# The own rows' decays on GpSimd, and an earlier condition for the next decay rows, in a gated DeltaNet layer

### What is the reference?

```python
gc = jnp.cumsum(_to_chunks(g, n), axis=-1)
decay = jnp.exp(jnp.where(incl, gc[..., :, None] - gc[..., None, :], -jnp.inf))
L = jnp.where(strict, jnp.einsum('bnhid,bnhjd->bnhij', k_beta, kc) * decay, 0.0)
...
attn_intra = jnp.einsum('bnhid,bnhjd->bnhij', qc, kc) * decay
...
o = (jnp.einsum('bhcd,bhde->bhce', q_i * jnp.exp(g_i)[..., None], S)
     + jnp.einsum('bhij,bhje->bhie', a_i, v_new))
```

### What was edited?

GpSimd computes `dg` of group g-1 right after it has split the second weight unit of group g, and the last group's after all units. It waits for the exponents (`dexp_done`) and, since `dg` has two buffers, for the attention product of two groups before. VectorE no longer has these sums in half levels 0 and 1. The DMA of the next rows waits for `dg_done` as before, and now also for `a_chain`, VectorE's product of the old decays into `amat`.

```diff
                 if g > 0:
                     sp.wait_ge(dg_done, 2 * g)
+                    sp.wait_ge(a_chain, 2 * g)
...
+            def own_decay(g):
+
+                pool.wait_ge(dexp_done, 2 * g + 2)
+                if g > 1:
+                    pool.wait_ge(attn_done, 2 * (g - 1))
+                for a in range(2):
+                    nc.gpsimd.tensor_tensor(dg[g % 2][:, a, :], ident[:, last_own], dcmat[:, a, NT - 1, last_own], ALU.add).then_inc(dg_done, 1)
+
...
-                if g > 0 and part == 2:
+                if g > 0 and part == 1:
+                    own_decay(g - 1)
+                elif g > 0 and part == 2:
                     mask_rows(pool, nc.gpsimd, g)
                 elif g > 0 and part == UNITS_GROUP - 1:
                     decayed_keys(g - 1)
+            own_decay(GROUPS - 1)
             decayed_keys(GROUPS - 1)
...
-                    if n < 2:
-                        nc.vector.tensor_tensor(dg[g % 2][:, n, :], ident[:, last_own], dcmat[:, n, NT - 1, last_own],
-                                                ALU.add).then_inc(dg_done, 1)
-                    elif n == 2:
+                    if n == 2:
```

### Where does the old version spend its time?

How to read it: one execution, slowest core, us unless ns; L and a number is a source line. 1 busy time by engine, 2 the same in 40 slices (tenths; PEclk the granted TensorE clock), 3 DMA queues, 4 the chain that set the end, 5 groups by cost and what they waited for, 6 DMA issues and landing times.

```text
span 467.9 us, 8021 instructions; the slowest of 8 cores (462.9 to 467.9 us)
## 1 busy us (share of the span) xinstructions
PE 454.0 (97%) x3013; PEld 336.0 (72%) x3013; DVE 286.7 (61%) x597; ACT 233.9 (50%) x651; POOL 145.0 (31%) x139
## 2 busy tenths in 40 slices
PE   7999998999999999999999999999999999999996
PEld 6774753688888888888898888889797675333432
DVE  1855575367968996896889688689767843100000
ACT  3845326753485467448547745854755452021111
POOL 2423019134631662463166346317200200000000
PEclk9899998999999999999999999999999999999999
DMA  7978998993301111120111111010508959999980
GB/s 199 310 249 238 344 283 282 304 341 144 116 29 47 61 46 47 46 91 21 47 69 47 46 46 45 3 46 1 181 1 284 340 200 317 325 343 346 335 319 22
DMA packets 10485, 76.72 MB, mean 164 GB/s; under 512 B 1168, under 2 KB 1616, under 8 KB 6992
## 3 DMA queue, kind: packets, MB, share of 16 engines
q1 hardware_dynamic: 10368, 76.18, 49.1%
q10 hardware_dynamic: 80, 0.03, 0.0%
HBM read 75.92 MB, written 0.29 MB: 163 GB/s over the span
## 4 chain that ended last, share of the span: by engine, by line
PE 84%; DVE 7%; DMA 6%; issue 1%; ACT 1%; SPq 0%; DVEq 0%; ACTq 0%
PE bank L726 26%; PE bank L1136 8%; PE bank L980 6%; DMA big<-in_wide_tiles 5%; PE bank L994 5%; PE bank L1157 4%; PE bank L785 3%; DVE va L1510 3%; PE bank L1022 3%; PE bank L902 2%; PE bank L770 2%; PE bank L909 2%; PE bank L881 2%; DVE pmat L1698 2%; PE bank L741 2%; PE bank L797 2%
## 5 line engine op out<-in xcount | busy, mean ns | idle before, releaser
L726 PE MATMUL bank<-h_hi,wlo 128*128 128x512 f32 x192 | 86.7, 452 | 3.3 <-DVE wlo L1469 2.4
L1355 ACT CAST ry<-bank 128x320 fp32r<-128x320 f32 x128 | 48.3, 429 | 75.6 <-PE bank L994 75.4
L690 POOL CAST whi<-wraw 128x512 fp32r<-128x512 f32 x47 | 37.1, 789 | 133.9 <-PE bank L726 91.3
L726 PE MATMUL bank<-h_hi,whi 128*128 128x512 f32 x192 | 75.7, 394 | 0.0
L726 PE MATMUL bank<-h_lo,whi 128*128 128x512 f32 x192 | 75.5, 393 | 0.0
L1698 DVE TENSOR_TENSOR pmat<-bank,cst 128x512 fp32r<-128x512 f32 (+1 forms) x96 | 63.2, 660 | 10.1 <-PE bank L994 7.4
L692 POOL TENSOR_TENSOR wlo<-wraw,whi 128x512 fp32r<-128x512 f32 x47 | 66.3, 1411 | 3.8
L980 PEld LDWEIGHTS bank<-pmat,ry 128*128 128x128 f32 x320 | 45.8, 190 | 19.8 <-DVE pmat L1698 10.4
L980 PE MATMUL bank<-pmat,ry 128*128 128x128 f32 x320 | 47.7, 271 | 0.8 <-DVE pmat L1698 0.4
L1510 DVE SCALAR_TENSOR_TENSOR va<-raw,cols,va 128x512 f32<-128x512 f32 x48 | 48.1, 1002 | 0.0
L726 PEld LDWEIGHTS bank<-h_hi,wlo 128*128 128x128 f32 x192 | 36.7, 191 | 9.0 <-issue 3.6
(11 more groups left out here) (237 smaller groups left out, 805.9 us busy)
## 6 DMA issues: line engine op xcount, KB each, us to landing
big<-in_wide_tiles SPq DMA_DIRECT2D x6, 2048.0 KB, 19.1
wraw<-in_kv_tiles SPq DMA_DIRECT2D x23, 512.0 KB, 3.4
late<-in_ffn_tiles SPq DMA_DIRECT2D x5, 2048.0 KB, 14.8
big<-in_out_tiles SPq DMA_DIRECT2D x4, 2048.0 KB, 16.6
big<-in_ffn_tiles SPq DMA_DIRECT2D x4, 2048.0 KB, 16.5
late<-in_down_tiles SPq DMA_DIRECT2D x3, 2048.0 KB, 20.6
dcmat<-decay_rows SPq DMA_DIRECT2D x8, 512.0 KB, 3.7
last<-in_ffn_tiles SPq DMA_DIRECT2D x2, 2048.0 KB, 18.3
```

The lines of the kernel that those rows point to most:

```text
L690: nc.gpsimd.tensor_copy(whi[slot][:, :, :], src).then_inc(hi_ready, 1)
L726: mm = nc.tensor.matmul(bank[stream_bank(st)][:, :], w[m % RING][:, k % HALF, :], r[:, k, :], start=(k == 0 and j == 0), stop=(k == KD - 1 ...
L1355: op = nc.scalar.copy(ry[:, a, 2 * hf:2 * hf + 2, :], ry_bank(a, hf))
```

### What were the times without the change?

| | |
|---|---|
| device time, median of 3 runs | 469.46 us (469.18 to 472.51) |
| the profiled execution, its time | 469.69 us |
| its span on the slowest core (core 2) | 467.9 us |
| spans of the 8 cores | 462.9 to 467.9 us |
| TensorE matmuls busy | 454.0 us, 97% |
| VectorE busy | 286.7 us, 61% |
| ScalarE busy | 233.9 us, 50% |
| GpSimd busy | 145.0 us, 31% |
| the chain that ended last | PE 84%, DVE 7%, DMA 6% |
| z weight loads, 2,048 KB each, issue to landing | 19.1 us (median of 6 with the q ones) |
| decay rows, 512 KB each | 3.7 us (median of 8), 16.5 us the longest |

### Faster or slower?

Change in run time: +0.73%.

The changed kernel took 474.78 us (median of 9 runs, 472.12 to 475.86), the kernel before 469.57 us in the runs beside it. The comparison of the two puts the ratio at 1.0073, 95% interval 1.004 to 1.0107: the change made the kernel slower by 0.7%, some 3.4 us. The two medians lie further apart, 5.2 us or 1.1%. Comparisons leave out executions in which cores of one die showed a lower granted clock, and the last two experiments, where cores 0 and 1 stood at 0.94 in both kernels, are read from the other cores.

The account below looks back on a forecast made before the run. It took TensorE, busy 97% of the span, to bound the kernel. From 469.46 us it took 0.4 (of the 1.5 us z weight wait) and 0.1 (of 0.4 us level mask waits): 469.0 us, range 467.7 to 470.2.

Parts of the forecast that it names:

- TensorE bounds the kernel and hardly waits for VectorE: Whole kernel: TensorE is busy 97% of the span; its waits on VectorE's level masks come to 0.4 us.
- 3.4 us of small sums leave VectorE: Steady groups: 16 sums of 0.21 us go to GpSimd; none of the 3.4 us is on the path.
- the rows would land earlier and be masked about 6 us earlier: Group shown: GpSimd masks the rows at about 270 to 273 us instead of 276.7 to 279.7.
- The step that failed: GpSimd's earlier row mask: a level mask inside the old stretch took 0.68 us, so no cost at the new place.
- the old stretch: The time of GpSimd's row mask in the kernel before, 276.7 to 279.7 us in the group shown.
- The strongest way to the other side: First two level masks of seven groups, stretched 0.4 us each by GpSimd's masks: 5.6 us, 475.1 us; over 1% slower: 3%.
- the head start of the last z weight load: Group 0: both requests on the SyncE queue move up about 1.8 us; most of it should be spent in the queue.
- The 0.4 us that I took off for it: Group 0: gain expected from TensorE's 1.5 us wait for the last z weight load.

Follow-up runs that it names:

- the last two experiments: Kernel before with query product moved behind third level mask: 464.13 against 464.18 us; changed kernel unedited again: 462.9 against 464.2 us, both cores 4 to 7.

### Why was the prediction wrong?

The prediction was 469.0 us, no change; the changed kernel took 474.78 us against 469.57, and the ratio of the two, 1.0073, is clear of noise.

The main cause is a collision of VectorE and GpSimd at the start of a group. The change lets the next decay rows land some 6 us earlier. GpSimd therefore starts its mask on them (2.6 us) a few tenths of a microsecond ahead of VectorE's query product, a multiply of two SBUF tensors which is the last work before the group's first level mask. The product does not slow down: it stands still until GpSimd's first mask instruction is over and ends 0.15 us behind it, after 1.14 to 1.38 us instead of 0.28. The level mask comes that much later, TensorE waits 0.7 to 0.9 us for it, and the group grows by all that the product grew, 0.9 to 1.1 us, since TensorE had been starting on that mask within 0.07 us of its end. In the first profile of the changed kernel this happened at 37 of the 40 starts of groups 2 to 6. A held group takes 41.1 us, one that isn't 40.2, and one of the kernel before 40.5: five times 0.6 is 3.0 us, of the 3.1 us by which groups 1 to 7 had grown. With this one product moved behind the third level mask and everything else of the change in place, a kernel ran in 0.9931 of the time of the kernel before beside it (465.37 us against 468.15). That is another set of runs than the one that gave the changed kernel's 1.0073.

Point by point:

- That TensorE bounds the kernel and hardly waits for VectorE was right of the kernel before (0.4 us of waits), but it said nothing of slack, and at a group's start there was none: TensorE began the first level matmul 0.05 to 0.07 us after the end of its mask, so that each tenth by which the mask came later was a tenth of the group.
- That 3.4 us of small sums leave VectorE and bring nothing is in line with the kernel that kept these sums on GpSimd but requested the rows at the old moment: 1.0028 of the time before, interval 0.9998 to 1.0058, so no gain.
- That the rows would land earlier and be masked about 6 us earlier was right: in the group shown, 0.6 us after its start instead of 6.9.
- The step that failed is "A level mask that ran inside the old stretch took the usual 0.68 us, so I expect no cost at the new place." The reading was correct, and level masks do keep 0.68 us (two in 1.27 us) at the new place. The conclusion was not, because it looked at one kind of instruction. A level mask reads PSUM and one SBUF table; the query product just ahead of it reads two SBUF tensors, and it took 1.14 to 1.38 us instead of 0.28, which held the level mask back. The old timeline had the sign: the in-place taps, which also read two SBUF tensors, took 1.17 instead of about 0.8 us beside the same mask.
- The same step left out what the taps would gain. With the mask off them they fell from 48.1 to 38.8 us on the slowest cores' pages. That is what the change can earn: with the product out of the way the kernel is 0.7% faster than before, while the same move of the product in the kernel before brought nothing (464.13 against 464.18 us on cores 4 to 7).
- The strongest way to the other side was given as 475.1 us, close to what came, but by stretched level masks, twice 0.4 us in seven groups. They did not stretch. The place was right and the instruction was not; that the total came near 474.78 us is luck.
- In group 0, the head start of the last z weight load was 1.8 us as forecast (mean of the 8 cores; 1.4 between the slowest ones), but all of it was spent before the landing, and not most of it: 74.7 against 74.4 us. The 0.4 us that I took off for it did not come; TensorE's wait for this load was 1.7 us against 1.5.

The Trainium skill has the mechanism, in "SBUF — State Buffer", section "SBUF: two separate sides": VectorE and GpSimd share a pair of ports that is locked for a whole instruction by whichever starts first, while the other blocks fully; a VectorE instruction with two SBUF inputs takes part in this against a GpSimd one that reads SBUF. The traces agree: 55 products that came 0.05 to 0.30 us after the mask ended 0.15 us behind its first instruction, and 15 that came ahead, one by 0.01 us, were not held.

What stays open: which order the rows' arrival gives in a timed execution can't be seen without its profile. In the second profile of the changed kernel only 18 of 30 starts were held, and cores 4 to 7 of that chip took 462.9 us against 464.2 us of the kernel before. With 41.1 us for a held group, 40.2 for one that isn't and 40.5 before, a third held is break-even (an estimate), and those cores had 8 of 20 in the profile: this accounts for the absent loss, not for a gain of 1.3 us. So the 0.7% belongs to the executions that were timed first. The kernels with the request, the mask or the product moved ran beside the kernel before in a set of runs in which the changed kernel itself was not timed; in the profile of the one with the product moved, the mask began ahead of the product's old place at 26 of 40 starts. And the 5.2 us between the two medians of the slowest core are more than the 4.0 us by which the cores grew on average in the one profile that was taken apart; that difference is not explained. The 0.9 us by which group 1 started later in the first profile went with stretches of a lower granted clock and did not return in three later profiles with the early request (102.5 to 103.0 us, against 102.7 us with the late one); that it was chance is likely, not shown.

### What carries over to other kernels?

Before moving work, or a request that starts work, on GpSimd, list VectorE's instructions at the new place by what they read, and look for the first one with two SBUF inputs ahead of something that the bound engine waits for: it can lose the whole GpSimd instruction, however short it is itself. A loss of this kind can be cured by moving the short instruction to a place with idle time behind it, without taking the whole change back: here the kernel with the product moved was 0.7% faster than before, and the one with the request put back was not faster at all. And an engine that is 61% busy and hardly ever waited for may still have less than a tenth of a microsecond to spare at one point of each round: look at the time from its result to the start of the instruction that uses it.

### What did the runs show of the hardware?

The hold is all or nothing and is decided by a few hundredths of a microsecond: mask ahead by 0.05 us, product 1.39 us; mask behind by 0.01 us, product 0.28 us.

I had not expected that an instruction with a single SBUF input is held as well. Where GpSimd's mask was held back until VectorE's first two level masks were done, GpSimd's next subtraction came to lie beside VectorE's first taps (a multiply by a column, float32, SBUF to SBUF). Two of these took 1.89 us instead of 0.87 in the kernel before: the first, 0.04 us ahead of the subtraction, its usual 0.48 us, the second 1.50 us, to 273.24, 0.28 us behind the subtraction's end (the latter's line below):

```profile
271.35 1.89 DVE L1520 TENSOR_SCALAR va<-raw,cols 128x512 f32<-128x512 f32 x2
...
271.39 1.57 POOL L701 TENSOR_TENSOR wlo<-wraw,whi 128x512 fp32r<-128x512 f32 x1
```

TensorE waited 0.28 us for the level mask behind them, in all of groups 2 to 6 on all cores. The same section of the Trainium skill names VectorE's two-port modes as the other case that takes the shared pair, and its section "Who interferes with whom" counts `tensor_scalar` among the operations that can enter them; the second tap's 1.50 us agrees.
